# Prompt attention of a hybrid decoder: GpSimd instead of ScalarE copies classes two to four of queries, keys and values

**Profile.** The page is one execution under the profiler, slowest core; times in us unless marked ns, Lnnn a source line. Parts: engine busy times, 40 slices in busy tenths (PEclk is TensorE's granted clock), DMA queues, the critical chain, the costliest instruction groups (busy, mean ns, idle before and its releaser), DMA issues.

```text
span 2637.8 us, 51790 instructions
## 1 busy us (share of the span) xinstructions
PE 2534.2 (96%) x21394; PEld 2413.1 (91%) x21408; DVE 1176.5 (45%) x1907; ACT 1210.8 (46%) x1746; POOL 736.4 (28%) x563
## 2 busy tenths in 40 slices
PE   7989999999999899999999899999999999999997
PEld 7967999999999899999899589989999998999997
DVE  4453677777411721021354437777763136310214
ACT  3253676776533342132242537677765324422322
POOL 4312111111112353333353131111111124433331
PEclk9999999999999999999999999999999999999998
DMA  4235467767776222222222256767677751222221
GB/s 144 81 125 218 115 192 205 179 183 200 171 166 152 73 80 88 88 88 88 80 90 80 109 226 156 200 169 191 183 188 175 171 135 61 91 88 88 87 89 66
DMA packets 87521, 353.43 MB, mean 134 GB/s; under 512 B 10800, under 2 KB 10864, under 8 KB 80928
## 3 DMA queue, kind: packets, MB, share of 16 engines
q0 software_dynamic: 36064, 167.93, 25.7%
q1 hardware_dynamic: 51264, 182.74, 21.8%
HBM read 321.55 MB, written 29.07 MB: 133 GB/s over the span
## 4 chain that ended last, share of the span: by engine, by line
PE 78%; DVE 8%; ACT 5%; DMA 3%; issue 3%; ACTq 1%; DVEq 1%; POOL 1%; SPq 0%; POOLq 0%
PE acc L447 21%; PE acc L448 21%; PE acc L450 21%; DVE region L1553 2%; PE px L801 1%; PE px L813 1%; DVE region L1665 1%; DVE region L1671 1%; PE acc L494 1%; PE acc L899 1%; DMA out_stout<-region 1%; PE px L661 1%; PE px L741 1%; PE px L701 1%; DVE region L1660 1%
## 5 line engine op out<-in xcount | busy, mean ns | idle before, releaser
L447 PE MATMUL acc<-xhi,whi 128*128 128x272 f32 x3552 | 988.7, 296 | 7.5 <-DMA wring_parts<-in_wst 3.9
L448 PE MATMUL acc<-xlo,whi 128*128 128x272 f32 x3552 | 958.1, 288 | 0.0
L450 PE MATMUL acc<-xhi,wring_parts 128*128 128x272 f32 x3552 | 736.3, 288 | 0.0
L950 ACT ACTIVATE whi<-wring 128x1024 fp32r<-128x1024 f32 x340 | 358.7, 1055 | 774.9 <-DMA wring<-in_wst 739.5
L447 PEld LDWEIGHTS acc<-xhi,whi 128*128 128x128 f32 x3552 | 669.0, 188 | 30.8 <-issue 26.3
L1812 POOL TENSOR_TENSOR wring_parts<-wring,whi 128x1024 fp32r<-128x1024 f32 x198 | 478.8, 2420 | 723.0 <-ACT whi L950 709.3
L448 PEld LDWEIGHTS acc<-xlo,whi 128*128 128x128 f32 x3552 | 668.8, 188 | 2.7
L450 PEld LDWEIGHTS acc<-xhi,wring_parts 128*128 128x128 f32 x3552 | 555.4, 188 | 0.0
L447 PE MATMUL acc<-region_parts,whi 128*128 128x272 f32 x1792 | 483.3, 289 | 0.0
L448 PE MATMUL acc<-big_parts,whi 128*128 128x272 f32 x1536 | 413.1, 288 | 0.0
L450 PE MATMUL acc<-region_parts,wring_parts 128*128 128x272 f32 x1792 | 370.8, 288 | 0.0
(11 more groups left out here) (235 smaller groups left out, 2769.1 us busy)
## 6 DMA issues: line engine op xcount, KB each, us to landing
wring<-in_wst SPq DMA_DIRECT2D x340, 512.0 KB, 3.6
wring_parts<-in_wst POOLq DMA_DIRECT2D x142, 512.0 KB, 6.7
region<-scratch_ac POOLq DMA_DIRECT2D x16, 1088.0 KB, 8.3
region<-in_st POOLq DMA_DIRECT2D x16, 1024.0 KB, 6.4
out_stout<-region POOLq DMA_DIRECT2D x16, 1024.0 KB, 7.6
big<-in_kc POOLq DMA_DIRECT2D x16, 768.0 KB, 6.6
big<-in_vc POOLq DMA_DIRECT2D x16, 768.0 KB, 7.9
out_kv<-region POOLq DMA_DIRECT2D x2, 3264.0 KB, 10.4
```

Source lines behind the costliest of these rows:

```text
L447: nc.tensor.matmul(o, w_hi_, hi, start=first, stop=False)
L448: nc.tensor.matmul(o, w_hi_, lo, start=False, stop=False)
L450: mm = nc.tensor.matmul(out[:, 512 * h:512 * h + HT], w_lo_, parts(h)[0], start=False, stop=last)
L950: hi = nc.scalar.activation(whi[:, slot, :], whole[:, slot, :], ACT.Copy)
```

**Old kernel.**

| measure | value |
|---|---|
| median of 3 runs | 2650.82 us (2650.47 to 2651.29) |
| profiled execution, own time | 2639.66 us |
| its span in the trace | 2637.8 us |
| TensorE matmul (PE) busy | 2534.2 us (96%) |
| ScalarE (ACT) busy | 1210.8 us (46%) |
| VectorE (DVE) busy | 1176.5 us (45%) |
| GpSimd (POOL) busy | 736.4 us (28%) |
| chain that ended last | PE 78%; DVE 8%; ACT 5%; DMA 3%; issue 3%; POOL 1% |
| GpSimd's subtraction of a 128x1024 tile (L1812) | 2420 ns mean |

**Task.**

```
DIL_PATTERNS = ((128, 1), (512, 4), (2048, 16)); HEADS_PER_GROUP = 4; SEQ = 512; DEPTH = 2
def dilated_group_attention(q, kv, q_offset, dilation, n_keys):
    ...
    steps = dilation * jnp.arange(n_keys)
    def one_block(args):
        idx = qi[:, None] - steps[None, :]
        valid = idx >= 0
        kvg = jnp.take(kv, jnp.maximum(idx, 0), axis=1).astype(jnp.float32)
        s = jnp.einsum('bqhd,bqkhd->bqhk', qblk.astype(jnp.float32), kvg[:, :, :, 0]) * scale
        s = jnp.where(valid[None, :, None, :], s, -jnp.inf)
        lse = jax.nn.logsumexp(s, axis=-1)
        p = jnp.exp(s - lse[..., None])
        o = jnp.einsum('bqhk,bqkhd->bqhd', p, kvg[:, :, :, 1])
        return o, lse
def dilated_mixture_attention(q, k, v, pos, kv_bufs):
    ...
    wts = jax.nn.softmax(jnp.stack(lses), axis=0)
    o = jnp.einsum('gblh,gblhd->blhd', wts, jnp.stack(outs))
```

**Change tried.** ScalarE keeps the first class's copies. The copies of classes two to four, three for each class, become GpSimd copies and stand in GpSimd's program right behind the store of new keys and values. For classes three and four GpSimd first waits for scores of an earlier class, which have read the buffer that it overwrites. The signal `staged` is raised behind a `drain`, as it was on ScalarE.

```diff
 # ScalarE
-                def stage(r):
-                    act.wait_ge(vr_t, 4 * L + r + 1)
-                    if r > 0:
-                        nc.scalar.activation(qr[:, r % 2], by_class[:, 0:6, :, r:r + 1].squeeze(), ACT.Copy)
-                        nc.scalar.activation(kr[:, r % 2], by_class[:, 8:12, :, r:r + 1].squeeze(), ACT.Copy)
-                    nc.scalar.activation(vr, by_class[:, 14:18, :, r:r + 1].squeeze(), ACT.Copy)
+                def stage_first_v():
+                    act.wait_ge(vr_t, 4 * L + 1)
+                    nc.scalar.activation(vr, by_class[:, 14:18, :, 0:1].squeeze(), ACT.Copy)
                     act.drain().then_inc(staged, 1)
...
-                stage(0)
+                stage_first_v()
                 for i in range(2 * RES):
                     if i > 0:
                         turned_probs(i - 1)
...
-                    if i % 2 == 0 and i // 2 + 1 < RES:
-                        stage(i // 2 + 1)
 # GpSimd
                 pool.drain().then_inc(qzs_ready, 1)
                 hold(pool, acc_free[0], read_of(L, T_QKV, 6, 5))
                 pool.dma_start(row(A["kv"], L, "o p t n -> (o p) t n"), qkvT[:, 6:18, :]).then_inc(kv_st, 16)
+                by_class = qkvT[:, :, 0:SEQ].rearrange("p t (n r) -> p t n r", r=RES)
+
+                def stage(r):
+                    if r > 1:
+                        pool.wait_ge(acc_done, COUNTED * L + N_ATT + 2 * (2 * r - 3) + 2)
+                    pool.tensor_copy(qr[:, r % 2], by_class[:, 0:6, :, r:r + 1].squeeze())
+                    pool.tensor_copy(kr[:, r % 2], by_class[:, 8:12, :, r:r + 1].squeeze())
+                    pool.wait_ge(vr_t, 4 * L + r + 1)
+                    pool.tensor_copy(vr, by_class[:, 14:18, :, r:r + 1].squeeze())
+                    pool.drain().then_inc(staged, 1)
+
+                for r in range(1, RES):
+                    stage(r)
```

**Predicted.** TensorE was taken to bound the kernel at 96% of the span. A 12.6 us delay in each of two layers less 0.8 us regained, about 24.5 us slower, led to a forecast of 2675 us, range 2660 to 2682.

**Outcome.** The edit cost 1.1% of the run time.

With the change the kernel takes 2678.95 us (median of 6 runs, 2673.45 to 2689.66) where the kernel before takes 2651.06 us (6 runs, 2645.42 to 2654.91). The ratio is 1.0109, interval 1.0084 to 1.0134: slower by 27.9 us in the medians, at a forecast of 2675 us within 2660 to 2682. Each ratio here is an estimate with a 95% interval; the quotient of the two medians can differ a little from it (here 1.0105) but lies inside the interval.

The account below looks back on a forecast made before the run.

Parts of the forecast that it names:

- The late start: Class two's scores, begun at 162.57 us before; GpSimd is free of the store's issue only at 164.49, so TensorE must wait.
- two-operand subtraction: Price of class two's copies on GpSimd: 1792 elements per partition at a 1024-element subtraction's 2.4 ns, about 4.2 us.
- The drain: Behind class two's copies, GpSimd's drain lasts until the store lands (10.7 us), ending near 175.2 us, 12.6 us late.
- two idle gaps of GpSimd: Signs for the drain: next work at 341.59 us after a load issued at 334.51; 8.35 us idle behind four cache loads.
- The sum: Attention in two layers: 2 x 12.6 - 0.8, about 24.5 us slower, all on TensorE's path.
- the gain on ScalarE: Copies taken off ScalarE in attention: at most about 0.2 us per class back, some 0.8 us in two layers.
- The strongest way to the other side: GpSimd's idle time before 161.72 us shrinks, leaving only the 0.8 us gain: 2650 us; within 0.2% had chance 0.05.
- The weaker case: Class two's drain doesn't wait for a store out of SBUF: 2 x 6.1 - 0.8, some 11.5 us, 2662 us; no chance given.

**Why the prediction was right.**

**Main cause.** The change made the kernel 27.9 us slower (ratio 1.0109, interval 1.0084 to 1.0134) because the copies of class two, which TensorE needs early, were given to GpSimd, which comes to them too late, and because their signal stands behind a drain that lasts until GpSimd's store of new keys and values has landed. TensorE stood still for 11.90 us in layer one and 13.35 us in layer two before class two's scores, where it had not waited before. With class two alone given back to ScalarE the kernel took 2650.73 us beside 2653.68 us before, so the loss hangs on that class alone. The attention, measured from the scores of its second step to those of its eighth in both layers, took 28.05 us more. Without the drain 17.5 us of that stayed, so the drain made 10.6 us of it. With the drain kept and the store issued behind class two's copies 13.6 us stayed, from the copies' late start and the lower clock behind the waits.

**The late start.** The prediction said that GpSimd gets free of the store's issue about 2 us after the scores used to begin, so that TensorE must wait whatever the drain does. Right: with the signal raised by the last copy, without a drain, TensorE still waited 6.09 and 7.52 us. The copies were priced at 4.2 us by a two-operand subtraction and took 3.57 us. GpSimd was already late when it came to the store: in layer one it had stood idle for 8.45 us behind four loads of the key cache, the last of which landed 8.6 us after its issue. No run put class two's copies ahead of that, so whether the late start can be saved there stays open.

**The drain.** The prediction took from two idle gaps of GpSimd, behind the cache loads and behind a state load, that a drain there lasts until transfers in flight have landed, and applied it to a store. Four readings bear it out. The next GpSimd work began 9.60 us after the store's issue, the store landing at 9.4. With half of the store it began after 5.75 us, the store landing at 5.6. With the store issued behind the copies, TensorE went on 0.2 us after the last copy. With class two back on ScalarE the whole store landed later, after 11.3 us, and GpSimd went on 11.52 us after the issue; so the drain follows the landing, and not the size of the store. "DMA: Bandwidth & Descriptors" of the Trainium skill, section "Anatomy of one DMA — SWDGE (gpsimd) path", fits a transfer that GpSimd issues with 2.0 us and the bytes over 436 GB/s; an estimate by it is 9.7 us for the 3264 KB and 5.8 us for the 1632 KB. The two landings of 9.4 and 5.6 us agree to 0.3 us; but the same 3264 KB took 10.1 and 10.7 us in the kernel before and up to 11.4 us in the other runs, so the estimate is near the fastest of them only.

**The sum.** The forecast was 2 x 12.6 - 0.8, about 24.5 us. It took TensorE's wait as 12.6 us in each layer, from the store's landing 10.7 us after its issue. The waits came to 25.25 us, near enough, but partly by luck. In layer one the wait was 11.90 us: the store landed in 9.4 us, and TensorE was ready earlier than the old start of the scores. In layer two, which the forecast took to be like layer one, it was 13.35 us: there GpSimd issued the store 3.34 us after TensorE was ready, and in layer one 1.90 us. Two smaller terms were off. The clock was left out: behind the wait TensorE worked at a mean granted clock of 0.55 (0.50 in layer two), the twelve score matmuls took 2.93 instead of 1.57 us, and from those of class two's first step to those of its second it was 8.46 and 8.88 us instead of 6.85. With the matmuls that add the mask ahead of the scores, about 0.45 us slower in each layer, that is some 4.5 us in all. "TensorE: Matmul & The Clock Gate" of the Trainium skill, section "What's actually happening", states two levels, 1.2 and 2.4 GHz; the rows agree, the stretches lying at 0.50 and 1.00 or at means between them. And the gain on ScalarE was too small in the sum: it took at most 0.2 us per class, as read from class three. But ScalarE's copies of class two had held up the step before by 0.56 us in each layer, and each later class gave back some 0.15 us, so it was about 1.7 us and not 0.8. 25.25 + 4.5 - 1.7 gives 28.1 us, and the attention's stretches measured 28.05.

**What did not happen.** The strongest way to the other side was that GpSimd's idle time ahead of the store would shrink, leaving a gain of 0.8 us. That idle time was 8.45 us after the change and 8.35 before. The weaker case, a drain that doesn't wait for a store, was worth 11.5 us by the forecast; the run without the drain had 17.5 us more in the attention than before. Its waits of 6.09 and 7.52 us come to 13.6 us, near the forecast's 2 x 6.1; most of the rest is the lower clock behind them, which the forecast left out.

**What to carry to other kernels.**

When copies are moved to an engine with idle time, ask when that engine can begin them and what its signal waits for, not how busy it is: here GpSimd was busy for 28% of the span and still too late. A signal behind a GpSimd drain is worth looking at wherever GpSimd has a transfer in flight: raise it by the last copy, or issue the transfer behind it. And a stall of TensorE costs more than its length when the clock falls in it: here some 2 us more for each stall.

**What the runs showed of the hardware that was not expected.**

GpSimd copied at full speed while its store was under way: 1.52 us for 128x768 with the store in flight and 1.54 us behind it, so only the drain waited, not the engine. The lower clock did not need the long stall: after an idle time of 6.09 us, in the run without the drain, the granted clock was 0.50 over the next 4.80 us, and the scores took the same 2.93 us as after 11.90 us. In the run with the later store it was 0.53 over 4.19 us after 5.10 us of idle time, and 0.64 over 4.01 us after 6.53 us.
